# Latent attention heads computed in pairs, and the three linear-attention score products of a block issued together

## What was changed

Heads in pairs, and three score products together.

Queries and keys keep their size but are laid out alternately, so that the key parts of two heads come out of one 128-row product. The 32 steps take the two heads of a pair in turn for each query block. The value product has values as its stationary and probabilities as its moving operand, so that head outputs come out with features on partitions, two heads in one bank. The reciprocal totals are spread over the partitions by TensorE with an identity product, copied by ScalarE, and multiplied in by VectorE; the turning of head outputs is gone. The low half of head outputs is made by GpSimd in place of VectorE. In the linear attentions the forward, retention and backward score products of a block are issued in one step, the retention scores in the second half of a bank, and VectorE applies the decay before the merging copy.

```diff
@@ -79,7 +79,7 @@
 BLOCK = KH * P
 SLOT_RING = (2, 1, 0)
 SPLITS = FT // 2
-MIX_START, MIX_REST = [0, 1, 6], [2, 3, 4, 5, 7]
+MIX_START, MIX_REST = [1, 6, 2], [3, 4, 5, 0, 7]
 TWO_PI = 6.283185307179586
 C1 = 6.28125
@@ -109,6 +110,18 @@
     if stage % 3 == 1:
         return {10: 4, 11: 5}.get(i, i % 2)
     return {FFN_PAIRS - 2: 4, FFN_PAIRS - 1: 3}.get(i, i % 2)
+def head_and_block(m):
+    return m // 8 * 2 + m % 2, m % 8 // 2
+def nope_rows(h):
+    return slice(h % 2 * NOPE, (h % 2 + 1) * NOPE)
+def rope_rows(h):
+    return slice((1 - h % 2) * NOPE, (2 - h % 2) * NOPE)
 def sums_slot(j):
@@ -258,12 +271,15 @@
         k_dec = const[:, C_KDEC:C_KDEC + CHUNK]
         chunk_dec = const[:, C_CDEC:C_CDEC + 1]
         sign = const[:, C_SIGN:C_SIGN + 1]
-        twice = const[:, C_TWICE:C_TWICE + 2 * ROPE]
+        twice = const[:, C_TWICE:C_TWICE + P]
         head_sel = const[:, C_HSEL:C_HSEL + 2]
         inv_freq = const[:, C_INV:C_INV + 1]
-        pair_out = (kt_gla, kt_ret)
+        q_of = (qT[:, 0, :], qT[:, 1, :], acc[:], q_spare[:])
+        k_of = (kT[:, 0, :], kT[:, 1, :], sin[:], zg[:])
+        head_share, head_out = (t[:].rearrange("p b f -> p (b f)") for t in (kt_gla, kt_ret))
+        p_of = (probT[:, 0, :], probT[:, 1, :], ks_ret[:])
         further = {3: W3, 4: W4, 5: W5}
@@ -711,27 +728,30 @@
...
                         mm(ps[:, RING[b], :], ckv[:, b * P:(b + 1) * P],
-                           wkv[:].rearrange("p (h c) -> p h c", h=HEADS)[:, :, NOPE:NOPE + DV],
+                           wkv[:, HEADS * NOPE:],
                            start=True, stop=True).then_inc(vm_psum, 1)
                     def make_q(h):
-                        if h >= 1:
-                            pe.wait_ge(k_kept, due(k_kept, h))
-                        if h >= 5 and h % 2:
-                            pe.wait_ge(headsL_ready, due(headsL_ready, (h - 3) // 2))
+                        if h % 2:
+                            pe.wait_ge(k_kept, due(k_kept, h + 1))
+                        elif h >= 4:
+                            pe.wait_ge(share_kept, due(share_kept, h // 2 - 1))
+                        elif h:
+                            pe.wait_ge(q_kept, due(q_kept, h))
+                            pe.wait_ge(q_ready, due(q_ready, h))
                         for k in range(2):
...
                         last.then_inc(q_psum, 1)
-                    def make_k(h):
-                        pe.wait_ge(q_kept, due(q_kept, h + 1))
-                        pe.wait_ge(q_ready, due(q_ready, h + 1))
-                        at = h * (NOPE + DV)
-                        mm(ps[0:NOPE, QK_BANK, :], wkv[:, at:at + NOPE], ckv[:], start=True, stop=True).then_inc(k_psum, 1)
+                    def make_k(i):
+                        pe.wait_ge(q_kept, due(q_kept, 2 * i + 1))
+                        pe.wait_ge(q_ready, due(q_ready, 2 * i + 1))
+                        mm(ps[:, QK_BANK, :], wkv[:, 2 * i * NOPE:(2 * i + 2) * NOPE],
+                           ckv[:], start=True, stop=True).then_inc(k_psum, 1)
                     def state_parts(b):
@@ -746,33 +766,33 @@
...
                         last.then_inc(ds_ready, 1)
-                    def gated_scores(b):
-                        pe.wait_ge(qg_ready, due(qg_ready, b + 1))
+                    def linear_scores(b):
+                        pe.wait_ge(qr_ready, due(qr_ready, b + 1))
                         if b:
                             pe.wait_ge(gr_ready, due(gr_ready, b))
-                            pe.wait_ge(o_kept, due(o_kept, b))
+                            pe.wait_ge(low_kept, due(low_kept, b))
                         else:
                             pe.wait_ge(state_ready, due(state_ready, BLK))
-                        for bank, k, kind in ((LIN_BANKS[0], kf, 0), (LIN_BANKS[1], kb, 1)):
+                        def diagonal(bank, at, k, kind):
                             for c in range(2):
                                 r = slice(c * CHUNK, (c + 1) * CHUNK)
-                                last = mm(ps[r, bank, 0:GV], k[:, b * P + c * CHUNK:b * P + (c + 1) * CHUNK],
+                                last = mm(ps[r, bank, at:at + GV], k[:, b * P + c * CHUNK:b * P + (c + 1) * CHUNK],
                                           qx[:, kind, b % 2, :, r], start=True, stop=True)
-                        last.then_inc(gated_scored, 1)
-                    def retention_scores(b):
-                        pe.wait_ge(qr_ready, due(qr_ready, b + 1))
+                            return last
+                        diagonal(LIN_BANKS[0], GV, rk, 2)
+                        diagonal(LIN_BANKS[0], 0, kf, 0).then_inc(ret_scored, 1)
+                        if b:
+                            pe.wait_ge(o_kept, due(o_kept, b))
+                        diagonal(LIN_BANKS[1], 0, kb, 1).then_inc(gated_scored, 1)
+                    def linear_values(b):
+                        pe.wait_ge(gr_ready, due(gr_ready, b + 1))
                         pe.wait_ge(low_kept, due(low_kept, b + 1))
-                        for c in range(2):
-                            r = slice(c * CHUNK, (c + 1) * CHUNK)
-                            last = mm(ps[r, LIN_BANKS[0], 0:GV], rk[:, b * P + c * CHUNK:b * P + (c + 1) * CHUNK],
-                                      qx[:, 2, b % 2, :, r], start=True, stop=True)
-                        last.then_inc(ret_scored, 1)
-                    def linear_values(b):
-                        pe.wait_ge(gr_ready, due(gr_ready, b + 1))
                         for kind, (attn, state) in enumerate(((attn_g, s_gla), (attn_r, s_ret))):
...
@@ -826,48 +849,59 @@
...
                     def scores(m):
-                        h, b = divmod(m, BLK)
+                        h, b = head_and_block(m)
                         if b == 0:
                             pe.wait_ge(q_ready, due(q_ready, h + 1))
-                            pe.wait_ge(k_kept, due(k_kept, h + 1))
+                            pe.wait_ge(q_kept, due(q_kept, h + 1))
+                            pe.wait_ge(k_kept, due(k_kept, h // 2 * 2 + 2))
+                        if m == 8:
+                            pe.wait_ge(kpe_copied, due(kpe_copied, 4))
                         if m == 0:
                             pe.wait_ge(vm_kept, due(vm_kept, BLK))
-                        mm(ps[:, RING[m % 4], 0:(b + 1) * P], qT[:, h % 2, b * P:(b + 1) * P],
-                           kT[:, h % 2, 0:(b + 1) * P], start=True, stop=True).then_inc(scored, 1)
+                        if m >= 4:
+                            pe.wait_ge(turn_kept, due(turn_kept, m - 3))
+                        mm(ps[:, RING[m % 4], 0:(b + 1) * P], q_of[h % 4][:, b * P:(b + 1) * P],
+                           k_of[h % 4][:, 0:(b + 1) * P], start=True, stop=True).then_inc(scored, 1)
                     def turn(m):
                         pe.wait_ge(exped, due(exped, m + 1))
-                        for kk in range(m % BLK + 1):
+                        for kk in range(head_and_block(m)[1] + 1):
                             last = nc.tensor.transpose(ps[:, RING[m % 4], kk * P:(kk + 1) * P],
...
                         last.then_inc(turned, 1)
-                    def values(m):
-                        h, b = divmod(m, BLK)
-                        pe.wait_ge(turn_kept, due(turn_kept, m + 1))
+                    def values(p):
+                        h, b = head_and_block(2 * p)
+                        pe.wait_ge(turn_kept, due(turn_kept, 2 * p + 2))
                         if b == 0 and h:
-                            pe.wait_ge(head_kept, due(head_kept, h))
+                            pe.wait_ge(heads_scaled, due(heads_scaled, h // 2))
                         for kk in range(b + 1):
-                            last = mm(ps[:, OUT_BANK, b * DV:(b + 1) * DV], probT[:, m % 2, kk * P:(kk + 1) * P],
-                                      v_mla[:, kk, h * DV:(h + 1) * DV], start=kk == 0, stop=kk == b)
+                            for e in range(2):
+                                last = mm(ps[e * DV:(e + 1) * DV, OUT_BANK, b * P:(b + 1) * P],
+                                          v_mla[:, kk, (h + e) * DV:(h + e + 1) * DV],
+                                          p_of[(2 * p + e) % 3][:, kk * P:(kk + 1) * P], start=kk == 0, stop=kk == b)
                         last.then_inc(valued, 1)
+                    def spread_shares(i):
+                        pe.wait_ge(share_ready, due(share_ready, i + 1))
+                        if i < HEADS // 2 - 1:
+                            pe.wait_ge(q_kept, due(q_kept, 2 * i + 4))
+                            pe.wait_ge(q_ready, due(q_ready, 2 * i + 4))
+                        for b in range(BLK):
+                            for e in range(2):
+                                at = 2 * b + e
+                                last = mm(ps[e * DV:(e + 1) * DV, QK_BANK, b * P:(b + 1) * P],
```

(224 more changed lines are left out.)

23 lines of the change are left out of this document (11 added, 12 removed).

## What the kernel has to compute

```python
def block_causal_attention(q, k, v):          # latent attention: 8 heads, 64+32 wide, values 64 wide
    s = einsum('bqhd,bkhd->bhqk', q_blk, k) * scale      # 4 query blocks of 128
    s = where(k_chunk <= q_chunk, s, min)                # chunks of 64
    p = softmax(s); return einsum('bhqk,bkhe->bqhe', p, v)
...
def gla_chunked(q, k, v, log_a):              # 4 heads, dk 32, dv 64, chunks of 64
    a_low = einsum(q*exp(b), k*exp(-b)); a_up = einsum(q*exp(-b), k*exp(b))
    attn = where(lower, a_low, a_up)
    return attn @ v + (q*exp(b)) @ state_before
def retention_chunked(q, k, v):               # same shapes, fixed decay
    scores = einsum(q, k) * decay_mat
    return scores @ v + (q * q_dec) @ state_before
def hybrid_mixer(h, ...):
    qh  = rms_norm(mq) @ w_q_up               # per head: 64 plain + 32 rotated
    kvh = rms_norm(mkv) @ w_kv_up             # per head: 64 key + 64 value
    ...
    return concatenate([o_mla, o_gla, o_ret]) @ w_out
```

## Baseline

| | |
|---|---|
| median of 3 runs | 1941.51 us (1937.45 to 1941.65) |
| the profiled execution's own time, its span | 1942.01 us, 1940.2 us |
| TensorE (PE) busy | 1913.5 us, 99% of the span |
| VectorE (DVE) busy | 1227.9 us, 63% |
| ScalarE (ACT) busy | 792.1 us, 41% |
| GpSimd (POOL) busy | 643.4 us, 33% |
| chain that ended last, by engine | PE 94%, DVE 2%, ACT 2%, issue 1%, POOL 1% |
| mean granted TensorE clock | 0.994 of full speed |

### Its profile

How to read it: one execution, slowest core, us unless ns; L and a number is a source line. 1 busy time by engine, 2 the same in 40 slices (tenths; PEclk the granted TensorE clock), 3 DMA queues, 4 the chain that set the end, 5 groups by cost and what they waited for, 6 DMA issues and landing times.

```text
span 1940.2 us, 31234 instructions
## 1 busy us (share of the span) xinstructions
PE 1913.5 (99%) x12796; PEld 1712.9 (88%) x12796; DVE 1227.9 (63%) x1631; ACT 792.1 (41%) x1148; POOL 643.4 (33%) x490
## 2 busy tenths in 40 slices
PE   8999999999999999999999999999999999999998
PEld 7999988997668999998899999889966789999886
DVE  6888844534555788872578888344354467888523
ACT  5344433333454444442443444232344544444322
POOL 4666500002230566620045664000022325666000
PEclk9999999999999999999999999999999999999999
DMA  4233333321003123233312333332200122222321
GB/s 154 88 109 108 109 130 121 110 82 44 1 23 130 47 107 108 108 109 131 130 44 88 108 108 109 130 133 93 86 22 5 62 87 88 107 92 105 127 101 66
DMA packets 27228, 179.91 MB, mean 93 GB/s; under 512 B 3283, under 2 KB 3445, under 8 KB 7158
## 3 DMA queue, kind: packets, MB, share of 16 engines
q1 hardware_dynamic: 25618, 173.63, 25.0%
q10 hardware_dynamic: 1508, 4.87, 0.8%
HBM read 176.39 MB, written 2.10 MB: 92 GB/s over the span
## 4 chain that ended last, share of the span: by engine, by line
PE 94%; DVE 2%; ACT 2%; issue 1%; POOL 1%; DMA 0%; SPq 0%; POOLq 0%; DVEq 0%; ACTq 0%
PE ps L467 27%; PE ps L469 27%; PE ps L468 27%; PE ps L836 2%; PE ps L725 1%; PE ps L854 1%; PE ps L479 1%; PE ps L646 1%; PE ps L647 1%; PE ps L648 1%; PE ps L734 1%; PE ps L843 1%; PE ps L781 0%; PE ps L787 0%; PE ps L811 0%
## 5 line engine op out<-in xcount | busy, mean ns | idle before, releaser
L467 PE MATMUL ps<-xH,WH 128*128 128x256 f32 (+2 forms) x1408 | 421.2, 299 | 0.6 <-DVE WL L1412 0.5
L469 PE MATMUL ps<-xH,WL 128*128 128x256 f32 (+2 forms) x1408 | 418.7, 297 | 0.0
L468 PE MATMUL ps<-xL,WH 128*128 128x256 f32 (+2 forms) x1408 | 418.7, 297 | 0.0
L467 PE MATMUL ps<-TH,WH 128*128 128x256 f32 x1216 | 344.1, 283 | 0.0
L468 PE MATMUL ps<-TL,WH 128*128 128x256 f32 x1216 | 344.1, 283 | 0.0
L469 PE MATMUL ps<-TH,WL 128*128 128x256 f32 x1216 | 344.1, 283 | 0.0
L1290 DVE TENSOR_TENSOR WL<-raw,WH 128x2048 fp32r<-128x2048 f32 x62 | 143.1, 2308 | 262.4 <-ACT WH L950 249.6
L467 PEld LDWEIGHTS ps<-xH,WH 128*128 128x128 f32 (+1 forms) x1408 | 268.9, 191 | 9.5 <-issue 1.9
L468 PEld LDWEIGHTS ps<-xL,WH 128*128 128x128 f32 (+1 forms) x1408 | 268.8, 191 | 8.4 <-issue 1.0
L469 PEld LDWEIGHTS ps<-xH,WL 128*128 128x128 f32 (+1 forms) x1408 | 268.8, 191 | 7.6
L467 PEld LDWEIGHTS ps<-TH,WH 128*128 128x128 f32 x1216 | 233.5, 192 | 0.0
(11 more groups left out here) (258 smaller groups left out, 3687.0 us busy)
## 6 DMA issues: line engine op xcount, KB each, us to landing
raw<-stream SPq DMA_DIRECT2D x156, 1024.0 KB, 4.8
norm_g<-norm_gains SPq DMA_DIRECT2D x11, 512.0 KB, 5.2
x<-x_in SPq DMA_DIRECT2D x4, 512.0 KB, 7.0
wq<-w_q_up ACTq DMA_DIRECT2D x4, 512.0 KB
out<-x SPq DMA_DIRECT2D x4, 512.0 KB, 2.8
const<-consts ACTq DMA_DIRECT2D x2, 578.5 KB
wkv<-w_kv_up ACTq DMA_DIRECT2D x2, 512.0 KB
cos<-positions ACTq DMA_DIRECT2D x2, 256.0 KB
```

The costliest lines, as they stand in the source:

```text
L467: mm(dst, wh, xh, start=start, stop=False)
L468: mm(dst, wh, xl, start=False, stop=False)
L469: return mm(dst, wl, xh, start=False, stop=stop)
```

## On the chip

The kernel needs nearly the same time, 0.16% less.

The kernel after takes 1937.37 us (median of 12 runs, 1934.34 to 1940.53) against 1940.54 us before (12 runs, 1937.45 to 1942.70): ratio 0.9984, 95% interval 0.9977 to 0.9992. So it is 3 us faster, where 19.5 were forecast. The profiled execution has a span of 1935.8 us, 4.4 less than that of before.

What follows compares the result with a forecast made beforehand. TensorE was taken to bound the loop of latent heads: 20.6 + 8.5 + 4.8 - 9.5 = 24.4 us less work, 5 us given back as waits, so 1941.5 - 19.5 = 1922 us, range 1911 to 1935.

Steps and rivals of the forecast that it cites:

- less work on TensorE comes off the end: Loop of latent heads: TensorE bounds it, so work removed shortens the kernel if the chain through VectorE and ScalarE keeps up.
- The saving on value products: Both loops: 320 value product instructions fall from 44.4 us (139 ns each) to 23.8 (74 ns each), 20.6 less.
- the turned products overlap: Value products loading 64 and moving 128 columns, alternating output halves, cost 74 ns each like the spread of the norms.
- the forecast's way to the other side: Value products not overlapping cost 142 ns each; gain about 3 us, new waits 10, ending at 1949; slower had chance 0.04.
- The other terms of work: TensorE: keys 8.5 us less, turns of head outputs 4.8 less, new spreads of the totals 9.5 more.
- The waits were mis-sized: Loops of both layers: 5 us of new waits given back, from query copy, uneven steps and GpSimd's first query products.
- the uneven steps: Loops: all value work lands on every second step, one source of the 5 us of new waits.
- VectorE's wait for the copy of a query: Loops: a query's rotated part waits for ScalarE's copy of the rest, one source of the 5 us of new waits.
- The three score products together: Score products issued together change no TensorE work, only waits; no separate gain was given.

## Afterwards

### Why the prediction was wrong

The main cause of the outcome: the change took about 15 us of work from TensorE, where 24.4 were forecast (1913.5 us busy before, 1898.3 after), and gave 10.8 us of it back as new waits of TensorE, where 5 were forecast (26.7 us idle before, 37.5 after; nearly all of the rise lies in the two loops). The waits came from where the work was put, not from the idea. With the value products of a pair issued one step later, the same kernel took 1923.12 us instead of 1937.37. With VectorE also no longer made to wait for ScalarE's copy of each query it took 1918.46, and TensorE idled 25.7 us again. A part of these two gains, 5 to 7 us by the estimate in the last point below, goes with TensorE's clock.

- **That less work on TensorE comes off the end was right.** With value products made twice, the kernel before took 32.0 us more and the kernel after 17.3 us more: added work reaches the end in both.
- **The saving on value products was mis-sized; this is the first step that failed.** The forecast took the group's busy time over its count, 139 ns for each instruction before, and 74 ns after from the group that spreads the norms, so 20.6 us less. In the chain of waits two heads' value products took 4.04 us before and 2.86 after, which is about 9.4 us less in all. By doubled products, 100 ns before and 54 after, it is 14.7. The price for after was about right (72 ns in place, and 54 where the products lengthen a run); that for before was not (101 ns in place, 100 when added). The busy time of many short groups counts the tail of each group's last instruction, which the next group overlaps: an instruction's record is 275 ns long where the next starts 112 ns later. The price of 74 ns came from rows of 16 in a row, where that tail counts for less, so the two prices were not of one kind. The page "Perfetto Trace Analysis" of the Trainium skill (section "Tensor Engine Instruction (MATMUL, LD_WEIGHTS)") says that the end of a matmul's record is estimated and not observed. The distances between starts, 112 ns beside records of 275, fit with that.
- **That the turned products overlap was right,** and so the forecast's way to the other side, 142 ns for each product without overlap, did not come about (54 ns each when added). The page "TensorEngine Tiling (Array Packing)" of the Trainium skill (section "Performance Considerations") names this case, a moving operand of 64 columns: swap the operands and put two column tiles side by side. The runs agree, with 54 ns against 100.
- **The other terms of work were near, each somewhat too large, and they too were priced by busy time.** By the chain, a key product took 1.00 us before for one head and 1.05 us after for two (7.6 us less, 8.5 forecast), a turn of four blocks of head outputs 0.44 us (3.5 less, 4.8 forecast), a spread of the totals 0.87 us (7.0 more, 9.5 forecast). With 9.4 for values that is 13.5 us of work less, not 24.4; the page's busy time says 15.2.
- **The waits were mis-sized; this is the second step that failed.** 5 us were allowed and 10.8 came. The forecast named the uneven steps, but did not work out what they do: all value work lies on even steps, right behind a turn, and the odd step before it can be as short as 0.9 us, while ScalarE needs about 0.5 us for the copy, behind its other work. TensorE stood 4.1 us of the first loop before value products for that copy. One step later these waits are gone, and TensorE's idle time went from 37.5 to 28.9 us. VectorE's wait for the copy of a query was named too, and taken for small because VectorE had slack over the whole loop. But the wait also delayed what stood behind it in VectorE's queue. Without it the kernel took 1930.48 us, 6.9 less. Of this about 4 us are the wait and the rest goes with the clock: at an equal granted clock of 0.998 it took 1930.02 to 1930.85 us against 1934.34. TensorE's waits for VectorE's part of a query went from 1.3 to 0.6 us around the first loop and those for the merging copy from 1.2 to 0.5; those before value products did not change.
- **The three score products together were the part that paid.** With them put back as before, the kernel took 1942.51 us, 5.1 more than the kernel after and 2 more than before. The forecast gave this part no gain, as it would change only waits. That it changes only waits is not shown: with them put back TensorE's idle time rose by 0.7 us (2.0 more in the loops) and its busy time by 4.0, though busy time also holds waits that are shorter than an instruction's record. VectorE had stood 7.5 us of the first loop for ScalarE's merging copy, with the retention's products and the value products of the linear attentions behind it; in the kernel after the decay stands in that place. That this is what brought the 5.1 us is argued from these waits, and was not tried by itself.
- **The clock took part, and this is settled only in part.** In both loops of the profiled kernel after, TensorE ran at a granted clock of 0.57 for 8 us after the norm squares, against 0.79 before, and 1.00 in those kernels that had later value products, no wait for the copy of a query, both, or value products made twice. The total at the lower level (1.2 GHz), the last microseconds left out, was the same before and after, 17.1 us in the profiled executions, since before had its longest such stretch between 430 and 440 us, ahead of the first mixer's loop. So the clock explains none of the difference between the two profiled executions. But it had a share in the variants: the one with both edits spent 3.4 us at the lower level, and half of 17.1 - 3.4 gives 6.8 of its 18.9 us as an estimate, while 11.8 fewer microseconds of idle time are the rest. At an equal clock of 0.998 it took 1917.81 to 1919.02 us against 1934.34 for the kernel after, so most of its gain is not the clock. What makes the clock fall in one kernel and not in the other was not isolated.

The forecast's sum with its two mis-sized terms replaced: 15.2 of work less and 10.8 of waits more give 4.4 us less, the difference of the two profiled spans; the medians differ by 3.2. Of the 15 us that the forecast missed by, 9.2 are work that was not saved and 5.8 are waits. (Its own terms, 24.4 less 5, make 19.4, which it took as 19.5.) That the kernel with both edits came near the forecast's 1922 us does not confirm the forecast's sum: there too the work saved is about 16 us (busy 1890.4, with the 6.8 of the clock put back, against 1913.5), and there are no new waits.

### What to carry to other kernels

Price an instruction by the distance between starts, or by what its group takes in the chain of waits, and never compare the busy time of short groups with that of long ones. Where work is gathered into every second step, look at what stands between each product and the copy that it needs. The shortest step decides whether the product waits, and one step of delay was worth nearly as much here (14.3 us, some 5 of them by the clock) as the work saved (about 15). A wait added to an engine with slack also delays what stands behind it in its queue (about 4 us here), so count it there and not against the engine's share of busy time. Before giving a variant's whole gain to its edit, compare runs of equal granted clock.

### What the runs showed of the hardware

- Plain float32 value products with 128 loaded and 64 moved columns cost 100 ns an instruction when added to a run; with 64 loaded and 128 moved columns, two output halves alternating, 54 ns, good to about 10.
- The granted clock fell to the lower level at places that moved between kernels whose code there was the same: in the stretch from 430 to 440 us, ahead of the loops that the change touches, it was 0.66 before, 1.00 after, and 0.83 in the kernel after without VectorE's wait for the copy of a query, with TensorE busy for all of the 10 us each time. Executions of one kernel differ with it by several microseconds: the kernel after took 1934.34 us at a granted clock of 0.998 and 1940.53 at 0.993, and with its value products made twice 1950.02 at 0.997 and 1959.63 at 0.993.
